# Rows of the normed activations without gaps, at the stride of the activation array

### Which function is being tuned?

```python
def rms_norm(x, g):
    y = xf * lax.rsqrt(jnp.mean(xf * xf, axis=-1, keepdims=True) + RMS_EPS)
    return (y * g.astype(jnp.float32)).astype(x.dtype)

def rwkv7_mixer(x, mu, w_rkv, ...):
    x_prev = jnp.pad(x, ((0, 0), (1, 0), (0, 0)))[:, :S]
    xx = x_prev - x
    r = (x + xx * mu[0]) @ w_rkv[0]
    xw = x + xx * mu[1]
    k = (x + xx * mu[2]) @ w_rkv[1]
    v = (x + xx * mu[3]) @ w_rkv[2]
    ...

def sqrelu_mlp(h, w_up, w_down):
    return jnp.square(jax.nn.relu(h @ w_up)) @ w_down

def first_block(x, mem, ...):     # rglru mixer, memory attention, MLP; rwkv mixer, attention, MLP
    ...
def second_block(x, mem, ...):    # dilated attention, convolution, memory attention; experts
    ...
```

### What was edited?

H becomes one flat stretch of 4608 columns per partition (18432 bytes, before 8 x 544 columns, 17408 bytes). It is seen in two ways. As H and HP its rows are 512 columns long and follow each other directly, as in A. As HS its rows are 516 columns long, with the tokens in the last 512 and the zero in column 3; the norm ahead of the RWKV mixer writes this view, and the six token-shift mixes read it. The two views cover the same memory. Wr, A and all that lies behind them start 1024 bytes later. Counted from the start of H, they start at 17408 bytes before (8 x 2048 + 1024) and at 18432 bytes after (9 x 2048); row k of H starts at 128 + 2176 k bytes before and at 2048 k after. No instruction is added or dropped.

```diff
-H0 = 32
+HW = 4608
...
-        H, HP = both("H", [P, DT, H0 + T])
+        wide_h, wide_hp = both("H", [P, 1, HW])
+        H = wide_h[:, 0, 0:DT * T].rearrange("p (k t) -> p k t", k=DT)
+        HP = wide_hp[:, 0, 0:DT * T].rearrange("p (k t) -> p k t", k=DT)
+        HS = wide_h[:, 0, 0:DT * (T + 4)].rearrange("p (k t) -> p k t", k=DT)
...
         def hn(k):
-            return H[:, k, H0:]
+            return H[:, k, :]
...
+        def shifted(k):
+            return HS[:, k, 4:]
+
         def hn_parts(k):
 
-            return HP[:, k, H0:], high(48 + k)
+            return HP[:, k, :], high(48 + k)
...
-                nc.scalar.activation(mixbuf(m, t), hn(t), ACT.Copy,
+                nc.scalar.activation(mixbuf(m, t), shifted(t), ACT.Copy,
...
-                nc.vector.scalar_tensor_tensor(out=mixbuf(m, t), in0=H[:, t, H0 - 1:H0 - 1 + T],
+                nc.vector.scalar_tensor_tensor(out=mixbuf(m, t), in0=HS[:, t, 3:3 + T],
...
-            nc.vector.memset(H[:, :, H0 - 1:H0], 0.0)
+            nc.vector.memset(HS[:, :, 3:4], 0.0)
...
-            norm_apply(dve, "l1n", xt, hn, gain(1, 0),
+            norm_apply(dve, "l1n", xt, shifted, gain(1, 0),
```

More of the change, by code:

```diff
@@ L292, in hn @@
         def hn(k):
-            return H[:, k, H0:]
+            return H[:, k, :]
         def high(n):
             return AP[n // 8][:, n % 8, :]
+        def shifted(k):
+            return HS[:, k, 4:]
         def hn_parts(k):
-            return HP[:, k, H0:], high(48 + k)
+            return HP[:, k, :], high(48 + k)
         def hn_parts_attn(k):
-            return HP[:, k, H0:], high(40 + k)
+            return HP[:, k, :], high(40 + k)
         def parts(first_high, first_low):
@@ L801, in early_parts_act @@
             for t in range(DT):
-                high_part(act, (n, t), HP[:, t, H0:], X[:, t, :], ready(t), scale=gain(t))
+                high_part(act, (n, t), HP[:, t, :], X[:, t, :], ready(t), scale=gain(t))
                 nc.scalar.activation(square(t), X[:, t, :], ACT.Square).then_inc(
@@ L808, in early_low @@
             nc.vector.scalar_tensor_tensor(
-                out=high(low0 + t), in0=X[:, t, :], scalar=gain(t), in1=HP[:, t, H0:],
+                out=high(low0 + t), in0=X[:, t, :], scalar=gain(t), in1=HP[:, t, :],
                 op0=ALU.mult, op1=ALU.subtract).then_inc(*mark("low_part_ready", (n, t)))
@@ L1055, in memory @@
         def memory(tag, k):
-            return {"a0": H[:, k, H0:H0 + M], "a1_": half[:, 64 + k, :], "c": half[:, 88 + k, :]}[tag]
+            return {"a0": H[:, k, 0:M], "a1_": half[:, 64 + k, :], "c": half[:, 88 + k, :]}[tag]
         def key_tile(tag, j):
@@ L1281, in hn_parts2 @@
         def hn_parts2(k):
-            return HP[:, k, H0:], LOW2[k]
+            return HP[:, k, :], LOW2[k]
         def head_columns(i):
@@ L1652, in second_act @@
             for k in range(DT):
-                high_part(act, ("normed", k), HP[:, k, H0:], PLAIN[k], [("normed_ready", ("cn", k))])
+                high_part(act, ("normed", k), HP[:, k, :], PLAIN[k], [("normed_ready", ("cn", k))])
             as_is, turned_ = (lambda v: v, lambda v: v), (class_order, by_class)
@@ L1752, in second_dve @@
                 if k:
-                    low_part(dve, ("normed", k - 1), LOW2[k - 1], PLAIN[k - 1], HP[:, k - 1, H0:])
+                    low_part(dve, ("normed", k - 1), LOW2[k - 1], PLAIN[k - 1], HP[:, k - 1, :])
             marked["norm_applied", "cn"] = ("normed_ready", ("cn", DT - 1))
@@ L2490, in program @@
         MIX_PARTS = {3: parts(16, 24), 4: parts(40, 8),
-                     5: lambda k: (HP[:, k, H0:], high(16 + k))}
+                     5: lambda k: (HP[:, k, :], high(16 + k))}
         def mix_high_act(act, m, t):
@@ L3338, in _ @@
                 pool.wait_ge(*at("products_done", ("w_y", 7)))
-                pool.dma_start(H[:, :, H0:H0 + M], a.memT).then_inc(*mark("loaded_a0", 0, 16))
+                pool.dma_start(H[:, :, 0:M], a.memT).then_inc(*mark("loaded_a0", 0, 16))
                 split_weights(pool, "w_out")
```

### What does the profiler show before the change?

The page is one execution under the profiler, slowest core; times in us unless marked ns, Lnnn a source line. Parts: engine busy times, 40 slices in busy tenths (PEclk is TensorE's granted clock), DMA queues, the critical chain, the costliest instruction groups (busy, mean ns, idle before and its releaser), DMA issues.

```text
span 3356.2 us, 39968 instructions
## 1 busy us (share of the span) xinstructions
PE 3192.9 (95%) x16724; PEld 2287.4 (68%) x16724; DVE 1061.9 (32%) x1792; ACT 1050.4 (31%) x1786; POOL 792.2 (24%) x399
## 2 busy tenths in 40 slices
PE   8999999999988888989999999999999999999996
PEld 6687788874868878757778877776788474333332
DVE  5334320217555555363240123425140231000001
ACT  4534432426642222124342332422332031111110
POOL 3122244430420000013234442210244022211110
PEclk9999999998998998799999999998999999999998
DMA  3241132221200000222232323211132247999996
GB/s 130 88 138 51 63 101 92 97 75 51 89 26 2 1 2 2 76 82 76 65 96 90 101 88 101 68 45 38 51 97 82 66 184 320 392 394 399 398 398 252
DMA packets 214337, 416.68 MB, mean 124 GB/s; under 512 B 18486, under 2 KB 195670, under 8 KB 201232
## 3 DMA queue, kind: packets, MB, share of 16 engines
q1 hardware_dynamic: 199248, 394.30, 31.8%
q0 software_dynamic: 14768, 19.83, 1.8%
q10 hardware_dynamic: 144, 0.01, 0.0%
HBM read 501.83 MB, written 16.79 MB: 155 GB/s over the span
## 4 chain that ended last, share of the span: by engine, by line
PE 85%; DVE 7%; ACT 3%; DMA 2%; issue 2%; POOL 1%; SPq 0%; DVEq 0%; ACTq 0%; POOLq 0%
PE product_banks L593 14%; PE product_banks L595 14%; PE product_banks L594 14%; PE product_banks L2220 9%; PE product_banks L561 5%; PE product_banks L2257 5%; PE product_banks L688 3%; PE product_banks L2728 1%; PE score_banks L1196 1%; PE stat_bank L816 1%; PE product_banks L1217 1%; PE product_banks L969 1%; DVE SC L2843 1%; PE score_banks L2751 1%; DMA A<-in_w_up 1%
## 5 line engine op out<-in xcount | busy, mean ns | idle before, releaser
L493 POOL TENSOR_TENSOR Wr_parts<-Wr,Wr_parts 128x1024 fp32r<-128x1024 f32 x202 | 490.6, 2430 | 1135.0 <-ACT Wr_parts L470 1135.0
L594 PE MATMUL product_banks<-A_parts,Wr_parts 128*128 128x512 f32 x1520 | 592.9, 390 | 0.0
L470 ACT ACTIVATE Wr_parts<-Wr 128x1024 fp32r<-128x1024 f32 x202 | 213.3, 1059 | 643.6 <-PE product_banks L595 597.0
L2220 PE MATMUL product_banks<-A,Wr 128*64 128x512 f32 x1312 | 340.5, 597 | 3.4 <-DMA A<-in_w_up 1.9
L593 PE MATMUL product_banks<-H_parts,Wr_parts 128*128 128x512 f32 x840 | 336.7, 401 | 3.0 <-POOL Wr_parts L493 2.5
L595 PE MATMUL product_banks<-H_parts,Wr_parts 128*128 128x512 f32 x840 | 330.1, 393 | 0.0
L594 PEld LDWEIGHTS product_banks<-A_parts,Wr_parts 128*128 128x128 f32 x1520 | 285.9, 188 | 62.3 <-issue 1.5
L493 POOL TENSOR_TENSOR shared_con_parts<-Wr,shared_con_parts 128x1024 fp32r<-128x1024 f32 x80 | 192.6, 2408 | 477.2 <-ACT shared_con_parts L470 477.1
L593 PE MATMUL product_banks<-A_parts,Wr_parts 128*128 128x512 f32 x680 | 266.5, 392 | 3.2 <-issue 1.7
L595 PE MATMUL product_banks<-A_parts,Wr_parts 128*128 128x512 f32 x680 | 264.6, 389 | 0.0
L2220 PEld LDWEIGHTS product_banks<-A,Wr 128*64 128x64 f32 x1312 | 108.0, 137 | 211.4 <-issue 206.8
(11 more groups left out here) (512 smaller groups left out, 5196.1 us busy)
## 6 DMA issues: line engine op xcount, KB each, us to landing
A<-in_w_down SPq DMA_DIRECT2D x29, 2048.0 KB, 12.5
A<-in_w_gate SPq DMA_DIRECT2D x28, 2048.0 KB, 11.3
A<-in_w_up SPq DMA_DIRECT2D x28, 2048.0 KB, 14.8
Wr<-in_m_w_up SPq DMA_DIRECT2D x32, 1024.0 KB, 5.1
Wr<-in_m_w_down SPq DMA_DIRECT2D x32, 1024.0 KB, 4.7
Wr<-in_w_in SPq DMA_DIRECT2D x32, 1024.0 KB, 5.3
Wr<-in_c_w_kv SPq DMA_DIRECT2D x16, 1024.0 KB, 5.2
Wr<-in_b_w_rkv SPq DMA_DIRECT2D x12, 1024.0 KB, 4.8
```

The costliest lines, as they stand in the source:

```text
L470: nc.scalar.activation(weight_parts(s)[0], loaded_part(s), ACT.Copy).then_inc(*mark("weights_high", s))
L493: nc.gpsimd.tensor_tensor(lo, loaded_part(s), hi, ALU.subtract).then_inc(*mark("weights_split", s))
L594: pe.matmul(bank[:, :], hi[:, k, :], x_lo, start=False, stop=False)
L2220: mm = pe.matmul(BK[r, 0 if kind == "gate" else 1, :], XT[b % 2][:, k * P + CAP * h:k * P + CAP * h + CAP], unit_rows((kind, b, h))[:, k, ...
```

### What were the times without the change?

| | |
|---|---|
| time, median of 3 runs | 3353.86 us (3349.96 to 3357.18) |
| profiled execution: its time, its span | 3358.01 us, 3356.2 us |
| PE busy | 3192.9 us, 95% of the span, 16724 matmuls |
| VectorE, ScalarE, GpSimd busy | 1061.9, 1050.4, 792.2 us |
| mean granted TensorE clock | 0.967 of full speed |
| share of PE in the chain that ended last | 85% |
| of it at lines 593, 595, 594 | 14% each |

### What was predicted before the run?

PE, busy for 95% of the span, was taken to bound the kernel where the change acts. 3353.9 less 8.7 gave 3345.2 us, taken as 3346 because part of the products hides behind other work; range 3340 to 3354.

### What happened to the run time?

Change in run time: -0.37%.

The changed kernel takes 3338.26 us (median of 8 runs, 3325.72 to 3341.91), the kernel before 3349.69 us beside it (8 runs). The ratio is 0.9963, with a 95% interval of 0.9946 to 0.998: faster by 0.2 to 0.54%. In the later experiments with several runs the kernel before ran 44 times more, with a median of 3348.3 us.

What follows compares the result with a forecast made beforehand.

Steps and rivals of the forecast that it cites:

- the rule of the place: Products on H: rows 2176 bytes apart, at other remainders of 2048 than rows of A, cost about 2.5 ns more per matmul.
- The term of the sum: Line 593 on H: three passes make 3480 matmuls, at 2.5 ns each 8.7 us saved.
- work hidden behind waits: Part of the products hides behind weight splitting and the norms, so 3346 us is taken instead of 3345.2.
- the starting time: Time of the whole kernel before the change, 3353.9 us, from which the prediction subtracted 8.7 us.
- the absolute place of the arrays behind H: Matmuls on A lose 2.5 ns each, those on H gain nothing: 3359 us; slower by over 0.2% had chance 0.06.
- alternating between two arrays: Products on H and A: switching arrays costs the 2.5 ns, time stays near 3354; within 0.2% had chance 0.36.
- The token-shift mixes: Mixes keep their odd-column read and length of 711 and 745 ns; a few ns on 48 of them is nothing.

### Why the prediction had the size of the gain, but not the time nor the rule of the place

**What sets the gain.** The main cause is shown. In the products that take the high part of the activations from H and the low part from A, the rows of H lay 2176 bytes apart, so every second row was 128 bytes off the start address modulo 256 (the remainder of 256) at which A and the weights lie. On the mean each matmul of these products cost about 2.5 ns more. The change puts every row of H at that remainder: the last tile of an up product now starts a matmul every 226.7 ns instead of 229.2, as products on A alone do. With all rows moved 128 bytes off again, everything else as changed, the kernel took 3346.42 us (0.9994 of before), and with only the arrays behind H moved 128 bytes it took 3348.12 us. With everything, H and its partners, moved by the same 128 bytes it kept the gain, at 3340.64 us.

**The term of the sum** was 3480 matmuls times 2.5 ns, 8.7 us, and it holds. Time goes roughly with the mean granted clock of a run, so time times clock compares runs: the median product is 3247.2 for 44 runs of the kernel before and 3238.8 for the 8 after, 8.4 us less. With three digits of clock each product is good to 1.7 us only, but the other placements fall on the same two sides: 3237.7 to 3239.4 for the three with all rows at one remainder of 256, and 3245.0 to 3247.4 for the three with rows 128 bytes off and ten runs each. The prediction took 0.8 us off for work hidden behind waits; the waits of PE did not grow, and that was harmless. It also left out 272 matmuls on rows of H that other lines issue, 0.7 us at the same price, an estimate.

**What failed: the starting time.** The prediction subtracted the gain from 3353.9 us, the median of three runs, and came to 3346, at the least 3340; the kernel took 3338.26. Those three runs lay high for their kernel: 44 later ones have a median of 3348.3 us, and the profiled one of before, at 3358.01 us, had a clock of 0.967, where most later ones had 0.969 or 0.970. 3348.3 less 8.7 is 3339.6 us, 1.3 us from what was measured. Runs of the kernel before spread from 3338.03 us (clock 0.974) to 3355.15 us, twice the gain, and the range had to be as wide below as this shows. So the step that failed is the starting time, put 5.6 us too high, and not the size of the gain. The measured gain of 0.37% has an interval of 0.2 to 0.54%, which holds the 0.26% that 8.7 us are.

**What failed: the rule of the place.** The prediction put the cost down to the stride of 2176 bytes and to rows of H that lie at other remainders of 2048 than rows of A. Neither must agree. With rows 2304 bytes apart and gaps between them the kernel took 3335.47 us (ratio 0.9957, 0.994 to 0.9973), and with A moved back to 1024 bytes off it took 3338.32 us (0.9972). A common remainder of 256 in all rows is enough. The kernel before shows it too: its last row of H already had the remainder of 2048 of A (128 + 7 x 2176 = 15360, and 17408 - 15360 = 2048), and in tiles that start without delay its three passes took 685 ns, as those of the other odd rows.

**The two rivals of the prediction.** One was that the absolute place of the arrays behind H makes A quick. With H as before and only these arrays at their new place the kernel took 3348.59 us (1.0004), and products on A alone stayed at a median of 389 to 390 ns wherever A and its weights moved together. The other was that alternating between two arrays costs the 2.5 ns by itself. The changed kernel still alternates, and runs at the pace of products on A alone.

**The token-shift mixes** kept their length, 709 ns on ScalarE and 747 ns on VectorE (before 711 and 745), as predicted: their odd column and the stride of 516 columns cost nothing.

**Where a page and the trace differ.** The Trainium skill, page "TensorE: Matmul & The Clock Gate", section "Step-by-step: what each phase is for", says that TensorE has two independent read ports of SBUF, one for the moving operand and one for weights, so that loading the next weights takes no read bandwidth from the running matmul. Here the distance between the two addresses still counts: with A and shared_con moved 128 bytes and Wr left, a matmul on A took 232.4 ns with weights from Wr and 227.2 ns with weights from shared_con. The measurement decides; that both reads meet somewhere is only a reading of it, and how was not tried.

**What stays open.** Before the change the three passes of a row of H that had the right remainder of 256 took 686.3 ns on the mean instead of 680. That is a mean of two patterns. In 73 of 140 tiles such a row took 679 to 680 ns, as if nothing were off, after a row 128 bytes off that took 694 to 695; in the other tiles the two took 685 to 686 ns and, the row with the right remainder, 694 to 695. Two such rows cost some 14 ns over 1360 in the first pattern and 20 in the second. With A and the weights moved 1024 bytes later the first pattern stood in 115 of 140 tiles, and the mean was 681.7. What picks the pattern isn't known. With rows at the stride of 2048 bytes the same 1024 bytes made no difference. Nor is it known which pair of moving operand, weights and next moving operand costs how much.

### What carries over to other kernels?

Where products on split parts (type fp32r, 512 columns) run back to back at full clock, give all their operands in SBUF, both moving operands and the weights, start addresses with the same remainder of 256 bytes. Offsets of 128 bytes and of multiples of 256 were tried, no finer ones. A header of 32 columns in one array cost about 8.7 us here, an estimate from 2.5 ns in each of 3480 matmuls. Look for it in the profile as a difference of a few ns between the medians of one line and shape with different operand names, and price it by the distance between starts, not by durations that overlap. When the gain is 0.3% and three runs spread over 7 us, compare time times granted clock, or take more runs, before trusting the starting time.

### What was not expected of the hardware?

- Moving A and shared_con 128 bytes against H and the weights in Wr was the dearest of all placements: 232.5 ns for matmuls on H and A, 231.5 on A alone, and 3355.71 us at a clock of 0.975, in one run. Two runs of the kernel before at nearly that clock, 0.974, took 3338.03 and 3340.24 us, 15 to 18 us less.
- The key product of the first memory attention takes rows of H as moving operand (256 columns, plain float32) with weights from Wr. Its matmuls start 216 ns apart in every placement of H, also where the split products lose 2 to 3 ns each. Of these two kinds only the three-pass products showed the effect.
- Between a mean granted clock of 0.969 and one of 0.974 of full speed the time of one kernel differed by up to 16 us: the kernel before took 3338.03 us at 0.974 and 3352.57 at 0.969, the one after 3325.72 at 0.974 and 3341.91 at 0.969.
